# A fused decoder layer: scaling of x and its low part move from GpSimd and ScalarE to VectorE

## The chip, the cores and the metric

The kernel runs on all 8 cores of one Trainium2 chip. Each core computes 128 of the 1024 rows of the output and does the shared work (keys and values of all tokens) for itself; the cores exchange nothing. The metric is device time of the slowest core in microseconds (us), and lower is better. The median of 3 runs of the kernel before is 433.14 us (431.98 to 435.37).

## The reference

A decoder layer with two attention groups, both on a sequence of 1024 tokens of width 1024. What matters here is its start: a modulated norm of x, and the projections that read it.

```python
mod = jax.nn.silu(c) @ w_ada[l] + b_ada[l]
shift1, scale1, gate1, shift2, scale2, gate2 = [m[:, None, :] for m in jnp.split(mod, N_MOD, axis=-1)]

h = rms_norm(x, norm_attn[l]) * (1.0 + scale1) + shift1
proj = h @ w_in[l]
q_sb, k_sb, v_sb, c_q, c_kv, k_rope = jnp.split(proj, cuts, axis=-1)
...
x = x + gate1 * (mixed @ w_out[l])
h = rms_norm(x, norm_ffn[l]) * (1.0 + scale2) + shift2
ffn = (jax.nn.silu(h @ w_gate[l]) * (h @ w_up[l])) @ w_down[l]
x = x + gate2 * ffn
```

All is float32. The kernel gets that accuracy out of TensorE by splitting each operand into a rounded high part (fp32r) and the low part that is left, and adding three products: high with high, high with low, low with high.

## The kernel before

x lies transposed in SBUF: `x_in` is 128 partitions by 8 chunks `j` of the model width (KD = 8) by 1024 tokens. The tokens are worked in two halves of 512 (`BANK`), called half 0 and half 1. The head of the kernel, up to about 162 us, runs like this.

- **Norm.** ScalarE squares x (`squares`, L610), VectorE adds the squares of half 0 (L930, L932), GpSimd those of half 1 (`add_squares`, L488, L498). TensorE sums over partitions (`token_squares`), VectorE makes the mean (`token_means`, L923), GpSimd the inverse root (L473), VectorE a diagonal (`roots_diagonal`, L942), TensorE spreads it to all partitions (`spread_roots`, L1413), and ScalarE copies it to `bc` (`roots_out`, L615).
- **First modulation.** For each chunk j, 1 MB of `ada1` weights arrives. VectorE multiplies and adds 6 of its 8 pieces into `acc1` (L952, then five times L955), TensorE sums that and adds the other two pieces (`modulation(j)` on TensorE, L1422 and L1424, six matmuls of one column), VectorE adds the bias (L960) and makes the scale `a1` (L962). TensorE alternates between PSUM banks 6 and 7 for it.
- **Modulated x.** GpSimd multiplies x by `bc` in place (`normed_x`, L479). ScalarE then reads it twice: with scale and shift into the high part `hH` (L623), and with scale and shift back into `x_in` (L625). The low part `hL` is their difference, on VectorE for half 0 (`h_low`, L966) and on GpSimd for half 1 (L506).
- **Keys.** `keys(hf, kt)` on TensorE is 12 matmuls of 512 columns for chunk kt, and waits for `hL` of its chunk. In half 0 each `modulation` stands in TensorE's queue ahead of `keys` of an earlier chunk, with idle-filling matmuls (`warm`, L1398) between.
- **Second modulation.** 32 pieces of `ada2` (512 KB each) go through 4 slots; VectorE adds each into `acc2` (`ada2_step`, L1005 and L1008), and SyncE issues piece s when piece s - 4 is added. The slots and `acc2` lie where the values `VS` will be copied, so no value leaves PSUM before all 32 are added (`ada2_acc`).
- **Values, then queries.** Values take 192 matmuls of 512 columns into all 8 PSUM banks. The query projection that follows needs banks 0 and 1, so it waits until VS has been copied out of them: after the last `ada2_step`, one `split(6)` (weights, L907) and a copy (L1036).

Each engine takes its instructions in the order in which they are written, and waits at the first one that is not ready. VectorE's order at the end of half 0 is: `hL` of the last chunk, ten `ada2_step`, `split(2)`, `keys_low` 0 to 3 (L1014, which waits for ScalarE's `keys_high`), `split(3)`, two `ada2_step`, `keys_low` 4 to 7, and the other 20 steps. `keys_high` waits for all of `hL`, since KH lies on `x_in`.

Of the kernel before, what the change touches and what calls it, by code (L numbers as in the profile page):

```python
# [18 lines left out]
S = 1024  # L19
# [47 lines left out]
WARM = 24, 10, 4, 36, 20  # L67

WARM_KEYS = 12, 14, 4, 8
# [59 lines left out]
def build(nc, io):  # L129
# [143 lines left out]
    def pair(b):  # L273
# [5 lines left out]
        ada1_acc mod1_mm mod1_add a1_done hH_done h_done hH_b h_b hL_done hL_b trig_args trig_done masks ada2_acc w_h w_l pe_chunk k_mm k_h k_l q_mm cq_sq  # L279
# [69 lines left out]
    def _(sp):  # L349
# [101 lines left out]
    def _(pool):  # L451
# [23 lines left out]
        def normed_x(hf, j):  # L475

            c = slice(BANK * hf, BANK * (hf + 1))
            pool.wait_ge(sem["bc_copied"], hf + 1)
            G.tensor_tensor(x_in[:, j, c], x_in[:, j, c], bc[:, c], ALU.mult).then_inc(sem["xr_done"], 1)  # L479

        inverse_root(X_ROW, 4)

        def add_squares(n):

            pool.wait_ge(sem["x_sq"], n + 5)
            if n > 1:
                pool.wait_ge(sem["sq_add_b"], n - 1)
            G.tensor_tensor(sq_sum[:], sq_sum[:], sq[n % 2][:], ALU.add).then_inc(sem["sq_add_b"], 1)  # L488

        for j in range(KD):  # L490
            normed_x(0, j)
            if j == 2:
                add_squares(1)
            elif j == 4:
                add_squares(2)
                add_squares(3)
                pool.wait_ge(sem["sq_add_b"], 3)
                G.tensor_tensor(sq_sum[:, 0, :], sq_sum[:, 0, :], sq_sum[:, 1, :], ALU.add).then_inc(sem["sq_add_b"], 1)  # L498
        inverse_root(X_ROW, 4, 4)
        for j in range(KD + 3):  # L500
            if j < KD:
                normed_x(1, j)

            if j >= 3:
                pool.wait_ge(sem["h_b"], j - 2)
                G.tensor_tensor(hL[:, j - 3, BANK:S], x_in[:, j - 3, BANK:S], hH[:, j - 3, BANK:S], ALU.subtract).then_inc(sem["hL_b"], 1)  # L506
# [71 lines left out]
    def _(act):  # L578
# [38 lines left out]
        def modulated(hf, j):  # L617

            c = slice(BANK * hf, BANK * (hf + 1))
            act.wait_ge(sem["a1_done"], j + 1)  # L620
            act.wait_ge(sem["xr_done"], KD * hf + j + 1)
            high, full = (sem["hH_b"], sem["h_b"]) if hf else (sem["hH_done"], sem["h_done"])
            A(hH[:, j, c], x_in[:, j, c], ACT.Identity, scale=a1[:, j:j + 1], bias=mod1[:, j:j + 1]).then_inc(high, 1)  # L623
            act.wait_ge(high, j + 1)
            A(x_in[:, j, c], x_in[:, j, c], ACT.Identity, scale=a1[:, j:j + 1], bias=mod1[:, j:j + 1]).then_inc(full, 1)  # L625

        for n in range(4):
            squares(n)
        roots_out(0)
        split(0)  # L630
        for j in range(KD):
            modulated(0, j)
            if j == 1:
                squares(4)
                squares(5)
            elif j == 2:
                squares(6)
                squares(7)
            elif j == 3:
                split(1)  # L640
            elif j == 6:
                roots_out(1)
# [256 lines left out]
    def _(dve):  # L899
# [44 lines left out]
        def ada1_steps(j, k0, k1):  # L944

            a = acc1[j % 3]
            for k in range(k0, k1):
# [25 lines left out]
        ada1_steps(0, 4, N_SUMMED)  # L973
        modulation(0)
        split(0)
        h_low(0)
        ada1_steps(1, 0, N_SUMMED)

        ada1_steps(2, 0, N_SUMMED // 2)
        modulation(1)  # L980
        ada1_steps(2, N_SUMMED // 2, N_SUMMED)
        h_low(1)
        ada1_steps(3, 0, N_SUMMED)
        modulation(2)
        ada1_steps(4, 0, N_SUMMED)
        for j in range(2, KD):
            if j < KD - 1:
                modulation(j + 1)
            h_low(j)
            if j == 3:  # L990
                split(1)
            elif j == 4:
                token_means(1)
            elif j == 5:
                roots_diagonal(1)
            if j < KD - 3:
                ada1_steps(j + 3, 0, N_SUMMED)
# [384 lines left out]
    def _(pe):  # L1382
# [527 lines left out]
```

## Time and profile before

The profiled execution took 430.87 us; its slowest core, core 2, spans 429.1 us, and the other 1.8 us lie around the span. That is 2.3 us under the median of the runs.

| | before |
|---|---|
| median of 3 runs | 433.14 us |
| profiled execution, and its span | 430.87 us, 429.1 us |
| spans of the 8 cores | 418.9 to 429.1 us |
| mean granted TensorE clock, by core | 0.950 to 0.971 |
| busy share PE, DVE, ACT, POOL | 88%, 75%, 51%, 23% |

PE is TensorE, PEld its weight loads, DVE VectorE, ACT ScalarE, POOL GpSimd and SP SyncE, whose DMA issues are marked SPq. A granted clock of 1.00 is 2.4 GHz and 0.50 is 1.2 GHz. L12 is line 12 of the kernel. A matmul record shows a length that overlaps the next one, so a stretch of matmuls is measured from start to start.

### The profile page before, as it was taken

How to read it: one execution, taken by the hardware profiler on the slowest of the kernel's cores; microseconds unless marked ns; L12 is line 12 of the kernel's file. 1: busy time of each engine (PE TensorE's matmuls, PEld its weight loads, DVE VectorE, ACT ScalarE, POOL GpSimd, SP SyncE). 2: the span in 40 equal slices, each digit the busy share in tenths (PEclk: the TensorE clock that was granted, in tenths of full speed). 3: DMA queues.
4: the chain of work that ended last, by engine and by line, in shares of the span. 5: the costliest groups of instructions: out<-in, count | busy, mean ns of one | idle time of the engine just before them, and what ended most of it. 6: DMA issues, size and time to landing. Idle time of an engine off the chain costs nothing.

```text
span 429.1 us, 5176 instructions; the slowest of 8 cores (418.9 to 429.1 us)
## 1 busy us (share of the span) xinstructions
PE 379.3 (88%) x2019; PEld 317.7 (74%) x2019; DVE 320.5 (75%) x334; ACT 216.7 (51%) x269; POOL 98.9 (23%) x73
## 2 busy tenths in 40 slices
PE   0798879978899948999989797799988999999996
PEld 0577768756788837998877576788977788888884
DVE  0669995895957674357599969746867988889974
ACT  3133613835300122332676365766686677777860
POOL 1154631997000000200138637140000000000000
PEclk9988569999999986999999969999999999999999
DMA  6999751684388982321020000009299999999961
GB/s 182 339 341 331 239 179 72 198 269 122 97 262 258 312 297 65 115 99 54 26 76 0 0 2 1 2 5 320 118 275 309 340 345 342 343 349 346 338 245 49
DMA packets 16456, 82.18 MB, mean 192 GB/s; under 512 B 2096, under 2 KB 2224, under 8 KB 10032
## 3 DMA queue, kind: packets, MB, share of 16 engines
q1 hardware_dynamic: 16432, 81.86, 58.2%
q8 instruction: 16, 0.26, 0.3%
q14 instruction: 8, 0.07, 0.0%
HBM read 81.33 MB, written 0.52 MB: 191 GB/s over the span
## 4 chain that ended last, share of the span: by engine, by line
PE 50%; DVE 19%; DMA 10%; POOL 7%; issue 7%; ACT 4%; SPq 1%; POOLq 0%; DVEq 0%; ACTq 0%
PE ps L1390 12%; PE ps L1392 12%; PE ps L1391 12%; DMA ada<-ada 7%; POOL hL L506 4%; DVE acc L955 3%; POOL x_in L479 3%; PE ps L1514 3%; PE ps L1386 3%; DVE left L1155 2%; DMA x_in<-xT 2%; DVE beta L1161 2%; PE ps L1398 2%; DVE acc L1008 2%; DMA draw<-gu 2%
## 5 line engine op out<-in xcount | busy, mean ns | idle before, releaser
L911 DVE TENSOR_TENSOR dL<-draw,dH 128x2048 fp32r<-128x2048 f32 x36 | 81.1, 2288 | 10.5 <-ACT dH L595 10.5
L595 ACT ACTIVATE dH<-draw 128x2048 fp32r<-128x2048 f32 x36 | 67.5, 1914 | 6.6 <-DMA draw<-down 5.4
L1008 DVE SCALAR_TENSOR_TENSOR acc<-ada,silu_c,acc 128x1024 f32<-128x1024 f32 x28 | 41.0, 1490 | 14.6 <-DMA ada<-ada 14.6
L1390 PE MATMUL ps<-WH,hH 128*128 128x512 f32 (+1 forms) x128 | 46.6, 364 | 1.1 <-DVE KL L1014 1.1
L585 ACT ACTIVATE WH<-raw 128x2048 fp32r<-128x2048 f32 (+4 forms) x14 | 21.4, 1532 | 46.8 <-DMA raw<-w_q 38.2
L1391 PE MATMUL ps<-WL,hH 128*128 128x512 f32 (+1 forms) x128 | 44.7, 349 | 0.0
L1392 PE MATMUL ps<-WH,hL 128*128 128x512 f32 (+1 forms) x128 | 44.7, 349 | 0.0
L473 POOL TENSOR_TENSOR rms<-ms,nhalf 128x1 f32<-128x1 f32 (+3 forms) x12 | 17.8, 1481 | 109.2 <-DVE ms L923 102.7
L1390 PE MATMUL ps<-dH,h2H 128*128 128x512 f32 x88 | 35.4, 402 | 1.3 <-DVE h2L L1351 1.3
L1392 PE MATMUL ps<-dH,h2L 128*128 128x512 f32 x88 | 34.4, 391 | 0.0
L907 DVE TENSOR_TENSOR WL<-raw,WH 128x2048 fp32r<-128x2048 f32 (+4 forms) x13 | 25.1, 1929 | 12.5 <-ACT WH L585 12.5
L1391 PE MATMUL ps<-dL,h2H 128*128 128x512 f32 x88 | 34.3, 390 | 0.0
L1390 PE MATMUL ps<-hH,WH 128*128 128x512 f32 x64 | 28.5, 446 | 5.6 <-POOL hL L506 4.7
L623 ACT ACTIVATE hH<-x_in,mod,a 128x512 fp32r<-128x512 f32 x16 | 13.0, 812 | 39.0 <-DVE a L962 29.5
L1398 PE MATMUL ps<-mask_own,identb 128*128 128x256 bf16 x132 | 20.2, 318 | 12.8 <-ACT sq L610 12.8
L479 POOL TENSOR_TENSOR x_in<-x_in,bc 128x512 f32<-128x512 f32 x16 | 27.5, 1740 | 10.0 <-ACT bc L615 10.0
L955 DVE SCALAR_TENSOR_TENSOR acc<-ada,silu_c,acc 128x256 f32<-128x256 f32 x40 | 26.9, 672 | 1.3
L1390 PEld LDWEIGHTS ps<-WH,hH 128*128 128x128 f32 x128 | 24.0, 188 | 5.1 <-DVE KL L1014 1.5
L1398 PEld LDWEIGHTS ps<-mask_own,identb 128*128 128x128 bf16 x132 | 14.9, 117 | 17.4 <-issue 14.2
L1392 PE MATMUL ps<-hH,WL 128*128 128x512 f32 x64 | 27.1, 423 | 0.0
L1391 PE MATMUL ps<-hL,WH 128*128 128x512 f32 x64 | 27.0, 422 | 0.0
L1391 PEld LDWEIGHTS ps<-WL,hH 128*128 128x128 f32 x128 | 24.0, 188 | 3.5 <-issue 1.0
(274 smaller groups left out, 898.5 us busy)
## 6 DMA issues: line engine op xcount, KB each, us to landing
draw<-gu SPq DMA_DIRECT2D x22, 1024.0 KB, 12.6
ada<-ada SPq DMA_DIRECT2D x32, 512.0 KB, 6.0
draw<-down SPq DMA_DIRECT2D x11, 1024.0 KB, 14.7
ada<-ada SPq DMA_DIRECT2D x8, 1024.0 KB, 10.1
x_in<-xT SPq DMA_DIRECT2D x8, 512.0 KB, 9.5
draw<-wout SPq DMA_DIRECT2D x4, 1024.0 KB, 10.7
raw<-w_q SPq DMA_DIRECT2D x4, 896.0 KB, 8.6
raw<-w_k SPq DMA_DIRECT2D x2, 1024.0 KB, 13.3
```

Of the source, the lines that this page charges most:

```text
L473: G.tensor_tensor(rms[:, row, at0:at0 + n], ms[:, row, at0:at0 + n], nhalf[:, 0:n], ALU.pow).then_inc(sem["pow_done"], 1)
L479: G.tensor_tensor(x_in[:, j, c], x_in[:, j, c], bc[:, c], ALU.mult).then_inc(sem["xr_done"], 1)
L585: A(WH[s][:, 0:width(i)], raw[s][:, 0:width(i)], ACT.Copy).then_inc(sem["w_h"], 1)
L595: A(late_high(j)[:], draw[j % NR][:], ACT.Copy).then_inc(sem["d_h"], 1)
L907: V.tensor_tensor(WL[s][:, 0:width(i)], raw[s][:, 0:width(i)], WH[s][:, 0:width(i)], ALU.subtract).then_inc(sem["w_l"], 1)
L911: V.tensor_tensor(dL[j % NR][:], draw[j % NR][:], late_high(j)[:], ALU.subtract).then_inc(sem["d_l"], 1)
L955: V.scalar_tensor_tensor(a[:], ada1[j % 4][:, k, :, :], silu_c[:, k:k + 1], a[:], ALU.mult, ALU.add).then_inc(sem["ada1_acc"], 1)
L1008: V.scalar_tensor_tensor(a, ada2[c][:], silu_c[:, k:k + 1], a, ALU.mult, ALU.add).then_inc(sem["ada2_acc"], 1)
L1390: mm(out, lhs[0], rhs[0], start=first, stop=False, skip_group_check=shared)
L1391: mm(out, lhs[0], rhs[1], start=False, stop=False, skip_group_check=shared)
L1392: return mm(out, lhs[1], rhs[0], start=False, stop=last, skip_group_check=shared)
L1398: mm(ps[:, bank, 0:2 * P], identb[:], mask_own[:].rearrange("p k n -> p (k n)"), start=True, stop=True)
```

## The change

- **VectorE** now scales x: `scaled_x` multiplies `x_in` by `a1` and `bc` in one instruction, for both halves. It also makes `hL` for both halves, as x plus shift minus `hH`, in one instruction. It takes over `add_squares` of half 1 too. The accumulation of `ada1` stays, a whole row of 6 steps at a time.
- **ScalarE** makes only `hH` (one activation with the shift as bias); the second activation is gone.
- **GpSimd** keeps the two inverse roots and nothing else in the head.
- **TensorE**: `modulation(0)` comes before `spread_roots(0)`, `modulation(1)` after it, then `modulation(kt + 2)` behind `keys(0, kt)`. The `warm` matmuls between chunks (`WARM_KEYS`) are gone. All of `modulation` uses PSUM bank 7.
- **Loads**: half 1 of x is loaded after `ada1` 6, no longer among `ada1` 2 to 4.
- **VectorE after the halves**: `keys_low` 0 to 3 and `split(2)` come first, then 6 `ada2_step`, `keys_low` 4 to 7, and the other 26.

```diff
@@ SyncE
-        load_ada1(1)
-        load_ada1(2)
-        load_x(4)
-        load_x(5)
-        load_ada1(3)
-        load_ada1(4)
-        load_x(6)
-        load_x(7)
+        for j in range(1, 6):
+            load_ada1(j)
         load_early(1)
-        load_ada1(5)
         load_ada1(6)
+        for n in range(4, 8):
+            load_x(n)
         load_ada1(7)
@@ GpSimd
-        for j in range(KD):
-            normed_x(0, j)
...
         inverse_root(X_ROW, 4, 4)
-        for j in range(KD + 3):
-            if j < KD:
-                normed_x(1, j)
...
@@ ScalarE
-            act.wait_ge(sem["a1_done"], j + 1)
-            act.wait_ge(sem["xr_done"], KD * hf + j + 1)
-            high, full = (sem["hH_b"], sem["h_b"]) if hf else (sem["hH_done"], sem["h_done"])
-            A(hH[:, j, c], x_in[:, j, c], ACT.Identity, scale=a1[:, j:j + 1], bias=mod1[:, j:j + 1]).then_inc(high, 1)
-            act.wait_ge(high, j + 1)
-            A(x_in[:, j, c], x_in[:, j, c], ACT.Identity, scale=a1[:, j:j + 1], bias=mod1[:, j:j + 1]).then_inc(full, 1)
+            act.wait_ge(sem["xr_b"] if hf else sem["xr_done"], j + 1)
+            A(hH[:, j, c], x_in[:, j, c], ACT.Identity, bias=mod1[:, j:j + 1]).then_inc(sem["hH_b"] if hf else sem["hH_done"], 1)
@@ VectorE
+        def scaled_x(hf, j):
+            c = slice(BANK * hf, BANK * (hf + 1))
+            dve.wait_ge(sem["bc_copied"], hf + 1)
+            dve.wait_ge(sem["a1_done"], j + 1)
+            V.scalar_tensor_tensor(x_in[:, j, c], x_in[:, j, c], a1[:, j:j + 1], bc[:, c], ALU.mult, ALU.mult).then_inc(sem["xr_b"] if hf else sem["xr_done"], 1)
+        def h_low(hf, j):
+            c = slice(BANK * hf, BANK * (hf + 1))
+            high, low_part = (sem["hH_b"], sem["hL_b"]) if hf else (sem["hH_done"], sem["hL_done"])
+            dve.wait_ge(high, j + 1)
+            V.scalar_tensor_tensor(hL[:, j, c], x_in[:, j, c], mod1[:, j:j + 1], hH[:, j, c], ALU.add, ALU.subtract).then_inc(low_part, 1)
...
         dve.wait_ge(sem["silu_done"], 1)
-        ada1_steps(0, 0, 2)
+        ada1_row(0)
+        modulation(0)
         token_means(0)
-        ada1_steps(0, 2, 4)
         roots_diagonal(0)
...
+        ada1_row(1)
         split(0)
...
         modulation(1)
...
+        scaled_x(0, 0)
+        for j in range(KD):
+            if j + 2 < KD:
+                ada1_row(j + 2)
+            if j + 1 < KD:
+                scaled_x(0, j + 1)
+            h_low(0, j)
+            if j + 2 < KD:
+                modulation(j + 2)
+            if j == 2:
                 split(1)
             elif j == 4:
+                add_squares(1)
+            elif j == 5:
+                add_squares(2)
+                add_squares(3)
...
+        for j in range(KD):
+            if j + 1 < KD:
+                scaled_x(1, j + 1)
+            h_low(1, j)
...
-        for s in range(0, 10):
-            ada2_step(s)
-        split(2)
         for n in range(4):
             keys_low(n)
-        split(3)
-        for s in range(10, 12):
+        split(2)
+        for s in range(0, 6):
             ada2_step(s)
         for n in range(4, 8):
             keys_low(n)
-        for s in range(12, N_ADA2):
+        for s in range(6, N_ADA2):
@@ TensorE
-        warm(WARM[3])
-        keys(0, 0)
         modulation(1)
-        warm(WARM_KEYS[0], 5)
-        modulation(2)
-        keys(0, 1)
-        modulation(3)
...
+        warm(WARM[3], 0)
+        for kt in range(KD):
+            keys(0, kt)
+            if kt + 2 < KD:
                 modulation(kt + 2)
             if kt == 5:
+                token_squares(1)
+            elif kt == 6:
                 spread_roots(1)
```

**VectorE in half 0.** In the kernel before, around chunk 2, VectorE's order is this (acc1 has three buffers, the digit behind its name is the buffer; `hL` here is of chunk 2):

```order
L960 TENSOR_TENSOR mod1_62<-ps,cols_55 128x2 [waits mod1_mm]
L962 SCALAR_TENSOR_TENSOR a1_63<-mod1_62,cols_55 128x1 [waits mod1_add]
L966 TENSOR_TENSOR hL_105<-x_in_92,hH_104 128x512 [waits h_done]
L952 TENSOR_SCALAR acc12_95<-ada11_89,silu_c_61 128x256 [waits mod1_mm,ada1_in5]
L955 SCALAR_TENSOR_TENSOR acc12_95<-ada11_89,silu_c_61,acc12_95 128x256 [waits ada1_acc] x5
```

In the changed kernel, from `hL` of chunk 0 to `hL` of chunk 1:

```order
L936 SCALAR_TENSOR_TENSOR hL_105<-x_in_92,mod1_62,hH_104 128x512 [waits hH_done]
L920 TENSOR_TENSOR mod1_62<-ps,cols_55 128x2 [waits mod1_mm]
L922 SCALAR_TENSOR_TENSOR a1_63<-mod1_62,cols_55 128x1 [waits mod1_add]
L912 TENSOR_SCALAR acc10_93<-ada13_91,silu_c_61 128x256 [waits mod1_mm,ada1_in3]
L915 SCALAR_TENSOR_TENSOR acc10_93<-ada13_91,silu_c_61,acc10_93 128x256 [waits ada1_acc] x5
L929 SCALAR_TENSOR_TENSOR x_in_92<-x_in_92,a1_63,bc_101 128x512 [waits a1_done,bc_copied]
L936 SCALAR_TENSOR_TENSOR hL_105<-x_in_92,mod1_62,hH_104 128x512 [waits hH_done]
```

The bias and scale of a chunk (L960 and L962 before, L920 and L922 now) stood ahead of `hL`, and now stand behind it, with the whole next row of `ada1` behind them.

**TensorE in half 0.** Before, the modulation of a later chunk (L1422, L1424) stands ahead of the keys of chunk 2, the first of whose matmuls is L1390:

```order
L1398 MATMUL ps<-mask_own_52,identb_50 128x256 x14
L1422 MATMUL ps<-ones_51,acc11_94 128x1 [waits ada1_acc,a1_done]
L1424 MATMUL ps<-silu_c_61,ada10_88 128x1 x2
L1422 MATMUL ps<-ones_51,acc11_94 128x1
L1424 MATMUL ps<-silu_c_61,ada10_88 128x1 x2
L1390 MATMUL ps<-hH_104,WH0_84 128x512 [waits w_l,hL_done]
```

In the changed kernel, from the last matmuls of keys of chunk 0 to the first of chunk 1 (the matmuls of keys are L1370 to L1372 there, the modulation L1402 and L1404):

```order
L1371 MATMUL ps<-hL_105,WH0_84 128x512
L1372 MATMUL ps<-hH_104,WL0_80 128x512
L1402 MATMUL ps<-ones_51,acc12_95 128x1 [waits ada1_acc,a1_done]
L1404 MATMUL ps<-silu_c_61,ada12_90 128x1 x2
L1402 MATMUL ps<-ones_51,acc12_95 128x1
L1404 MATMUL ps<-silu_c_61,ada12_90 128x1 x2
L1370 MATMUL ps<-hH_104,WH0_84 128x512 [waits w_l,hL_done]
```

The modulation of chunk kt + 2 moved from ahead of a `keys` that waits for `hL` to behind one, and no `warm` stands beside it.

## Rows read from the trace of the kernel before

**Rows 1.** Chain of waits, start us, us, what: GpSimd's part of half 1.
```profile
74.96 5.96 POOL x_in L479 x4
...
97.12 8.02 POOL hL L506 x4
```
**Rows 2.** Chain of waits: the way to the query projection.
```profile
151.89 6.38 DMA ada<-ada
...
158.29 1.28 DVE acc L1008
...
162.16 10.26 PE ps L1514 x36
```
**Rows 3.** Windows: us, busy of each engine (instructions), PEclk, DMA share, GB/s.
```profile
119.00:158.50 39.50, 36.49 (x161) 29.88 (x160) 25.03 (x20) 5.11 (x3) 0.00 (x0) 0.99 0.91 286
...
345.00:400.00 55.00, 55.00 (x252) 45.02 (x251) 49.34 (x39) 41.29 (x39) 0.00 (x0) 1.00 1.00 345
```
**Rows 4.** Timeline of VectorE: start us, us, instruction, [idle before, releaser].
```profile
16.22 0.35 DVE L952 TENSOR_SCALAR acc<-ada,silu_c 128x256 f32<-128x256 f32 x1
...
18.78 0.16 DVE L923 TENSOR_SCALAR ms<-ps 128x4 f32<-128x4 f32 x1 [1.70 <-PE ps L1407]
...
20.26 0.69 DVE L942 TENSOR_TENSOR diag<-ident,rms 128x512 f32<-128x512 f32 x1 [0.40 <-POOL rms L473]
...
26.13 2.28 DVE L907 TENSOR_TENSOR WL<-raw,WH 128x2048 fp32r<-128x2048 f32 x1
...
30.01 0.34 DVE L952 TENSOR_SCALAR acc<-ada,silu_c 128x256 f32<-128x256 f32 x1
30.39 2.57 DVE L955 SCALAR_TENSOR_TENSOR acc<-ada,silu_c,acc 128x256 f32<-128x256 f32 x5
...
34.55 0.16 DVE L960 TENSOR_TENSOR mod<-ps,cols 128x2 f32<-128x2 f32 x1 [0.29 <-PE ps L1424]
```
**Rows 5.** Timeline of all engines, the same columns: a modulation and a chunk's keys on TensorE.
```profile
30.14 0.49 PE L1390 MATMUL ps<-hH,WH 128*128 128x512 f32 x1 [0.72 <-DVE hL L966]
...
33.01 0.38 PE L1422 MATMUL ps<-ones,acc 128*128 128x1 f32 x2
```
**Rows 6.** Chain of waits on TensorE in half 0, and the spreading of the roots.
```profile
58.78 0.56 PE ps L1422 x2
...
61.48 0.64 PE ps L1390
62.11 0.43 PE ps L1391
...
65.81 0.23 PE ps L1391
...
73.28 0.98 PE ps L1413 x2
```
**Rows 7.** Groups by form, VectorE, 108 to 160 us: count | busy us, mean ns | idle.
```profile
L1008 DVE SCALAR_TENSOR_TENSOR acc<-ada,silu_c,acc 128x1024 f32<-128x1024 f32 x22 | 27.7, 1283 | 14.5 <-DMA ada<-ada 14.4
```
**Rows 8.** Windows of 1 us, columns as in rows 3.
```profile
43.00:44.00 1.00, 0.00 (x0) 0.00 (x0) 1.00 (x2) 0.00 (x0) 0.76 (x1) 1.00 1.01 401
...
45.00:46.00 1.00, 1.00 (x7) 1.00 (x8) 0.93 (x3) 0.97 (x3) 0.00 (x0) 0.52 0.53 213
54.00:55.00 1.00, 1.00 (x4) 0.78 (x3) 1.00 (x1) 0.00 (x0) 1.00 (x2) 0.50 0.75 139
...
94.00:95.00 1.00, 0.06 (x1) 0.06 (x1) 1.00 (x1) 0.43 (x1) 1.00 (x2) 1.00 1.24 283
155.00:156.00 1.00, 0.49 (x3) 0.06 (x1) 0.59 (x2) 0.00 (x0) 0.00 (x0) 1.00 0.97 397
```
**Rows 9.** Timeline: the rounding of the first keys, and the first matmul of the values.
```profile
105.16 2.06 ACT L651 ACTIVATE KH<-ps 128x512 fp32r<-128x512 f32 x4 [4.47 <-POOL hL L506]
...
110.40 0.39 PE L1390 MATMUL ps<-WH,hH 128*128 128x512 f32 x1
```
**Rows 10.** Timeline of SyncE: the fifth to the eighteenth piece of `ada2`.
```profile
79.79 39.09 SPq L369 DMA_DIRECT2D ada<-ada  x14
```

More of the change, by code:

```diff
@@ L65 @@
 N_SUMMED = 6
-WARM = 24, 10, 4, 36, 20
-WARM_KEYS = 12, 14, 4, 8
+WARM = 24, 10, 4, 30, 20
 LOW_BANK = [2, 3, 4, 5, 0, 1, 6, 7]
@@ L942, in roots_diagonal, with ada1_row @@
             V.tensor_tensor(diag[hf][:], ident[:].unsqueeze(1).broadcast_to([P, 4, P]), rms[:, X_ROW, 4 * hf:4 * hf + 4].unsqueeze(2).broadcast_to([P, 4, P]), ALU.mult).then_inc(sem["diag_done"], 1)
-        def ada1_steps(j, k0, k1):
+        def ada1_row(j):
             a = acc1[j % 3]
-            for k in range(k0, k1):
+            for k in range(N_SUMMED):
                 if k == 0:
@@ new lines, in h_low, with add_squares @@
+        def h_low(hf, j):
[3 more added lines that the diff above has]
+            V.scalar_tensor_tensor(hL[:, j, c], x_in[:, j, c], mod1[:, j:j + 1], hH[:, j, c], ALU.add, ALU.subtract).then_inc(low_part, 1)
+        def add_squares(n):
+            dve.wait_ge(sem["x_sq"], n + 5)
+            if n > 1:
+                dve.wait_ge(sem["sq_add_b"], n - 1)
+            V.tensor_tensor(sq_sum[:], sq_sum[:], sq[n % 2][:], ALU.add).then_inc(sem["sq_add_b"], 1)
@@ L984, in _ @@
-        modulation(2)
[L985 to L990, printed above, removed]
+        scaled_x(0, 0)
[7 more added lines that the diff above has]
+                modulation(j + 2)
+            if j == 2:
                 split(1)
@@ L992, in _ @@
             elif j == 4:
-                token_means(1)
[L994 to L997, printed above, removed]
+                add_squares(1)
+            elif j == 5:
+                add_squares(2)
+                add_squares(3)
+                dve.wait_ge(sem["sq_add_b"], 3)
+                V.tensor_tensor(sq_sum[:, 0, :], sq_sum[:, 0, :], sq_sum[:, 1, :], ALU.add).then_inc(sem["sq_add_b"], 1)
+            elif j == 6:
+                token_means(1)
@@ L999, in ada2_step @@
+        roots_diagonal(1)
+        scaled_x(1, 0)
+        for j in range(KD):
+            if j + 1 < KD:
+                scaled_x(1, j + 1)
+            h_low(1, j)
         def ada2_step(s):
@@ L1025, in _ @@
             keys_low(n)
-        for s in range(12, N_ADA2):
+        for s in range(6, N_ADA2):
             ada2_step(s)
-            if s == 21:
+            if s == 12:
+                split(3)
+            elif s == 22:
                 split(4)
@@ L1415, in modulation @@
         def modulation(j):
-            if j >= 2:
-                pe.wait_ge(sem["a1_done"], j - 1)
+            if j:
+                pe.wait_ge(sem["a1_done"], j)
             pe.wait_ge(sem["ada1_acc"], N_SUMMED * (j + 1))
             for c in range(2):
-                out = ps[:, 6 + j % 2, c:c + 1]
+                out = ps[:, 7, c:c + 1]
                 mm(out, acc1[j % 3][:, c, :], ones[:, 0:1], start=(c == 0), stop=False, skip_group_check=True)
@@ L1440, in _ @@
         token_squares(0)
-        warm(WARM[1])
+        warm(WARM[1], 0)
+        modulation(0)
         spread_roots(0)
-        warm(WARM[2])
-        modulation(0)
-        warm(WARM[3])
-        keys(0, 0)
         modulation(1)
-        warm(WARM_KEYS[0], 5)
-        modulation(2)
-        keys(0, 1)
-        modulation(3)
-        warm(WARM_KEYS[1], 5)
-        for kt in range(2, KD):
-            if kt == 3:
-                warm(WARM_KEYS[2], 5)
-            elif kt == 4:
-                token_squares(1)
-                warm(WARM_KEYS[3], 5)
-            if kt < KD - 2:
+        warm(WARM[3], 0)
+        for kt in range(KD):
+            keys(0, kt)
+            if kt + 2 < KD:
                 modulation(kt + 2)
             if kt == 5:
+                token_squares(1)
+            elif kt == 6:
                 spread_roots(1)
-            keys(0, kt)
         pe.wait_ge(sem["a1_done"], KD)
```

46 lines of the change are left out of this document (7 added, 39 removed).

## Prediction

> **What bounds the kernel now.** I read the chain of waits of the head first, then the timeline of each engine there, then windows for the clock and the transfers, and last the groups by form for the price of one instruction. The head ends where the query projection starts, at 162.16 us [rows 2]; all that follows hangs on that moment, and the change touches nothing behind it.
>
> The reader is to see two bounds in a row. From 74.96 to 105.12 GpSimd sets the pace: it scales x and makes `hL` for the 8 chunks of half 1 in 30.2 us [rows 1]. Keys end and the values begin at 110.40 [rows 9]. The values then run without a wait worth naming to about 155.5 [rows 8]: 45.1 us for 192 matmuls, 0.235 each. But the queries don't follow at once. They wait until the last `ada2` piece has landed at 158.3, is added, and the values are copied, which is 3.9 us more [rows 2]. So the second bound is the stream of `ada2`: from 119.0 to 158.5 the queues moved 286 GB/s with a DMA share of 0.91, while VectorE was busy 25.03 of 39.5 us [rows 3]. The stream can run before that, because ten steps of `ada2` stand ahead of `keys_low` on VectorE: from 79.79 SyncE issues pieces 5 to 18 [rows 10]. The 28 pieces from the fifth on have thus about 78 us, and TensorE's work of half 1 and the values hides nearly all of it.
>
> **What the change removes.** GpSimd's 30.2 us of half 1 fall away, and 16 activations of ScalarE, which was not late. A step of 1024 columns on VectorE takes 1283 ns with GpSimd idle [rows 7], which it now is.
>
> **What it adds on VectorE.** Two instructions of three operands and 512 columns for each chunk and half. The trace has that form at 256 columns (five in 2.57 us, 0.51 each, [rows 4]) and at 1024 (1.28, [rows 7]); on the line between them 512 columns take 0.77, and the two-operand form of 512 columns takes 0.69 [rows 4]. I take 0.77. With ScalarE's activation between them these are no bound of their own in half 1: 1.54 us per chunk against TensorE's 12 x 0.235 = 2.8.
>
> **The start of half 0.** A row of `ada1` is 0.34 and five steps, 2.9 us [rows 4]. `modulation` costs 34.55 - 33.01 = 1.5 on TensorE up to VectorE's answer [rows 4, 5]. So row 0 from 16.22 to 19.1; ten `warm` and modulation 0 with its bias, to about 22; mean, root and diagonal, 20.26 - 18.78 + 0.7 = 2.2, to 24.2; row 1, to 27.1; `split(0)`, 2.3, to 29.4; then bias 0.3, scaled x 0.77, row 2 in 2.9, scaled x and `hL` 1.5: 34.9. In the kernel before that point was 30.1 [rows 5]. This costs 4.8 us.
>
> **The loop of half 0** is where the forecast is made. In the changed order VectorE waits, right behind `hL` of chunk j, for the modulation of chunk j + 2, and TensorE has that behind `keys(0, j)`, which waits for this very `hL`. Behind VectorE's wait stand the next row of `ada1`, the next scaled x and the next `hL`, and for that `hL` TensorE waits again. So the two engines take turns, and nothing of one lies beside the other. One turn of VectorE: bias 0.3, row 2.9, 0.77, 0.77, in all 4.7. One turn of TensorE at 2.4 GHz: keys 33.01 - 30.14 = 2.9 [rows 5] and modulation 1.5, in all 4.4. At 1.2 GHz: keys 12 x 0.43 = 5.1, modulation 61.48 - 58.78 = 2.7 [rows 6], in all 7.8. A period is 9.1 us at the one clock and 12.5 at the other.
>
> The clock: TensorE stands still 4.7 us in every period, and no `warm` fills it. After 1.7 us of idling around 43 it fell to 0.50 at 45 and was there still at 55, with TensorE busy all the while [rows 8]. Gaps of under 2 us in half 1 left it at 1.00 [rows 8]. Longer gaps in each period make me expect a fall in each, with a rise before the burst is over. I take 10.8, the middle. The page "TensorE: Matmul & The Clock Gate" of the Trainium skill, section "HAM oscillation — how this bites in real kernels", says that short bursts between long waits start slow every time, and so speaks against this change. Taken to the end, with all of each burst slow, it would make the period 12.5 us and give the rival "slow throughout" below.
>
> `hL` of chunk 5 ends five periods after chunk 0's, plus `split(1)` 2.3 and one sum of squares of 1024 columns, 1.25 (by [rows 7]): 34.9 + 54 + 3.55 = 92.5. `hL` of chunk 6 follows TensorE's turn of about 6.1, bias 0.3, the other sums 2 x 1.25 + 0.7, and 1.54, so 11.1 later. Call this moment H: 103.6 (93.4 at the fast clock, 113.8 at the slow one).
>
> **Half 1 and values.** Keys of chunk 6 take 2.9, the spreading of the roots 1 to 2 [rows 6], keys of chunk 7 2.9; meanwhile `bc` is copied and the first `hL` made. TensorE begins half 1 at H + 8 and runs through: 96 x 0.235 = 22.6, then 45.1 for the values. They end at H + 75.7. With nothing else, the queries would start at about 180, already 18 us later than before.
>
> **The stream of `ada2`.** VectorE's first `ada2_step` now stands behind all of half 1, behind `keys_low` 0 to 3 and `split(2)`. From H + 5.7 sixteen instructions of 0.77 lead to H + 18, KH and KL (the first KH started as soon as `hL` was complete at 105.16, [rows 9]) to H + 21, the split to H + 23.3, one step to H + 24.5. Then the fifth piece is issued, at 128 where it was 79.8 before. Behind it come 28 x 0.524 MB and three weight chunks of 0.917 MB, 17.4 MB; at 286 GB/s 61 us. Then 3.9 us to the queries: H + 89.4 = 193.0. That is 30.8 us after 162.16, and later than the values by 14.
>
> **The sum.** 429.1 + 30.8 = 459.9 of span, 461.7 with the 1.8 around it. The profiled execution lay 2.3 under the median of the runs, so 464 is the forecast. No term behind the queries: engines, clock and loads there follow from TensorE's progress, and it starts from an idle spell as before.
>
> **Rivals.**
> - *Slow throughout*: every burst at 1.2 GHz, H = 113.8, queries at 203.2, 474 us. For it: ten microseconds at 0.50 with TensorE busy [rows 8]. Against: keys in a row did bring the clock back, their spacing fell from 0.43 to 0.23 us at 65.8 [rows 6].
> - *Fast clock*: period 9.1, H = 93.4, queries at 182.8, 454 us. For it: the gaps of half 1 at 1.00. Against: these are less than half as long.
> - *A faster stream*: from 345 to 400 us the queues moved 345 GB/s [rows 3]; at that rate 17.4 MB take 50.5 us, the queries start at H + 78.9, and the time is 454; with the fast clock as well, 443. Against: those loads are larger pieces, with nine slots and not four.
> - *Not slower*: the alternation does not bite, since VectorE's new instructions overlap TensorE's turn. It decides where H + 78.9 falls to 162.2, at a period of about 7.1 us, and gives 433. The written order speaks against it: every wait in the loop leads to the next.
>
> **Chances.** The forecast (period 10 to 11.8, stream near 286 GB/s) 0.57; slow throughout 0.13; fast clock 0.09; faster stream 0.15; not slower 0.03; the rest 0.03 beyond the ends. The range takes in the forecast, slow throughout with 4 us for a slower stream, and either of the two at 454 with 5 us below: 449 to 478. Slower by over 1% (about what a measurement of this kernel can tell from no change) holds in all but "not slower": 0.95; within 1% 0.03; faster 0.02.
>
> **What would show it.** In the changed profile VectorE waits for TensorE ahead of the bias of chunks 2 to 7, about 4.4 to 7.8 us each, and TensorE for VectorE's `hL` 4.7 us each; keys of half 1 without waits; the first `ada2_step` near 127; the last landing near 189; queries near 193, with TensorE idle some 14 us ahead of them. Wrong would be the working if these waits are absent, if DMA stands idle after 128, or if VectorE, not a landing, is the last releaser of the queries.

## The result, and the profile after

The changed kernel takes 464.33 us in the median of 4 runs (463.96 to 464.72), the kernel before 432.75 us in 4 runs beside it (431.98 to 435.37). The ratio is 1.072, with a 95% interval from 1.067 to 1.077: slower by 7%. The profiled execution took 464.72 us; its slowest core, core 5, spans 462.9 us, and the other 1.8 lie around it.

In some runs of the experiments below the cores of one die had a lower granted clock (about 0.89 where the others had 0.95) and took longer; the runs that this clearly lengthened are left out of the times and ratios, and of experiment 6 no run is free of it.

First the page of the changed kernel: busy time of each engine, the row of TensorE's granted clock in 40 slices of 11.6 us, and two groups, the first of the three products of the keys (L1370) and the steps of `ada2` on VectorE (L989).

```profile
PE 381.2 (82%) x1971; PEld 320.1 (69%) x1971; DVE 317.6 (69%) x362; ACT 202.9 (44%) x253; POOL 47.2 (10%) x45
...
PEclk9958666668999998589999997999998999999999
...
L1370 PE MATMUL ps<-hH,WH 128*128 128x512 f32 x64 | 31.7, 496 | 27.4 <-DVE hL L936 27.1
L989 DVE SCALAR_TENSOR_TENSOR acc<-ada,silu_c,acc 128x1024 f32<-128x1024 f32 x28 | 35.5, 1283 | 18.0 <-DMA ada<-ada 17.8
```

TensorE's busy share fell from 88% to 82% and VectorE's from 75% to 69%: nobody is fuller than before, so the time went into waits. The clock is at 6 tenths in the five slices from 46 to 104 us, most of half 0, and the keys' first product waited 27.1 us for `hL`.

The next view is the timeline of VectorE in half 0, of core 5: start, duration, line, operation, and in brackets the idle time ahead of it with what ended it.

```profile
34.22 0.75 DVE L936 SCALAR_TENSOR_TENSOR hL<-x_in,mod,hH 128x512 fp32r<-128x512 f32 x1
39.32 0.16 DVE L920 TENSOR_TENSOR mod<-ps,cols 128x2 f32<-128x2 f32 x1 [4.36 <-PE ps L1404]
39.52 0.16 DVE L922 SCALAR_TENSOR_TENSOR a<-mod,cols 128x1 f32<-128x1 f32 x1
39.60 0.35 DVE L912 TENSOR_SCALAR acc<-ada,silu_c 128x256 f32<-128x256 f32 x1
39.99 2.57 DVE L915 SCALAR_TENSOR_TENSOR acc<-ada,silu_c,acc 128x256 f32<-128x256 f32 x5
42.47 0.75 DVE L929 SCALAR_TENSOR_TENSOR x_in<-x_in,a,bc 128x512 f32<-128x512 f32 x1
43.14 0.75 DVE L936 SCALAR_TENSOR_TENSOR hL<-x_in,mod,hH 128x512 fp32r<-128x512 f32 x1
50.83 0.16 DVE L920 TENSOR_TENSOR mod<-ps,cols 128x2 f32<-128x2 f32 x1 [6.95 <-PE ps L1404]
...
102.69 0.74 DVE L936 SCALAR_TENSOR_TENSOR hL<-x_in,mod,hH 128x512 fp32r<-128x512 f32 x1
```

This is one turn of VectorE, word for word as the order has it: bias, row of `ada1`, scaled x, `hL`, then a wait for TensorE's next modulation. The last of these `hL` here (chunk 6) ends at 103.4. TensorE's side of the same stretch, its timeline around the second turn:

```profile
35.02 0.50 PE L1370 MATMUL ps<-hH,WH 128*128 128x512 f32 x1 [0.58 <-DVE hL L936]
...
37.89 0.28 PE L1402 MATMUL ps<-ones,acc 128*128 128x1 f32 x2
...
43.94 0.79 PE L1370 MATMUL ps<-hH,WH 128*128 128x512 f32 x1 [4.65 <-DVE hL L936]
...
48.80 0.63 PE L1372 MATMUL ps<-hH,WL 128*128 128x512 f32 x1
49.22 0.42 PE L1402 MATMUL ps<-ones,acc 128*128 128x1 f32 x2
```

The first keys take 37.89 - 35.02 = 2.9 us and the second 49.22 - 43.94 = 5.3: the clock has fallen in the gap. The waits of the whole head, by who waited for whom (us in total, times, longest), and windows of TensorE alone (length, busy, instructions, granted clock, DMA share, GB/s) show that this goes on:

```profile
DVE mod L920 <- PE ps L1404: 39.9, 8, 7.0
PE ps L1370 <- DVE hL L936: 27.1, 6, 6.8
DVE acc L989 <- DMA ada<-ada: 17.8, 13, 3.8
PE ps L1484 <- DVE VS L1016: 15.8, 1, 15.8
```

```profile
41.00:42.00 1.00, 0.00 (x0) 1.00 0.33 74
43.00:44.00 1.00, 0.06 (x1) 0.50 1.31 385
48.00:49.00 1.00, 1.00 (x4) 0.50 1.05 305
50.00:51.00 1.00, 0.80 (x8) 1.00 1.03 356
58.00:59.00 1.00, 1.00 (x3) 0.50 1.03 434
66.00:67.00 1.00, 0.00 (x0) 0.50 0.46 184
```

Then half 1 and the stream. First SyncE's issue of the fifth `ada2` piece and what follows, then the chain of waits up to the queries, to be read beside [rows 2], then three windows with all engines (PE, PEld, DVE, ACT, POOL, each with its instructions, then clock, DMA share and GB/s):

```profile
128.17 25.37 SPq L367 DMA_DIRECT2D ada<-ada  x14
```

```profile
184.23 6.33 DMA ada<-ada
190.58 1.28 DVE acc L989
...
193.72 0.70 DVE VS L1016
...
194.46 10.00 PE ps L1484 x36
```

```profile
34.00:104.00 70.00, 39.21 (x157) 32.47 (x155) 30.70 (x61) 10.76 (x12) 0.00 (x0) 0.68 0.38 128
128.00:190.00 62.00, 50.35 (x221) 41.03 (x220) 44.46 (x38) 7.50 (x7) 0.00 (x0) 0.94 0.89 288
178.00:195.00 17.00, 1.16 (x4) 0.69 (x3) 13.93 (x13) 4.80 (x6) 0.00 (x0) 0.64 0.75 268
```

The fifth piece is issued at 128.17 and not at 79.79 [rows 10]. The last one lands at 190.6, and the queries start at 194.46 and not at 162.16 [rows 2], 32.3 us later. TensorE stood still for 15.8 us ahead of them. In the first window TensorE is busy 39 of 70 us, at a clock of 0.68.

### The profile page after: what moved, and what is told of

It is laid out like the page before. It is cut to its first block, busy times and chain, and to the rows that moved or that the text cites. A ratio compares the mean times of both kernels' runs of the same rounds, so it can differ in the third digit from the quotient of the medians.

```text
span 462.9 us, 5066 instructions; the slowest of 8 cores (454.0 to 462.9 us)
## 1 busy us (share of the span) xinstructions
PE 381.2 (82%) x1971; PEld 320.1 (69%) x1971; DVE 317.6 (69%) x362; ACT 202.9 (44%) x253; POOL 47.2 (10%) x45
## 4 chain that ended last, share of the span: by engine, by line
PE 54%; DVE 23%; DMA 12%; issue 7%; ACT 3%; SPq 1%; POOL 0%; POOLq 0%; DVEq 0%; ACTq 0%
PE ps L1370 14%; PE ps L1371 13%; PE ps L1372 13%; DMA ada<-ada 10%; DVE acc L915 3%; PE ps L1484 3%; PE ps L1366 3%; DVE left L1135 2%; DVE acc L989 2%; PE ps L1404 2%; DMA x_in<-xT 2%; DVE hL L936 2%; DVE beta L1141 2%; DVE x_in L929 2%; PE ps L1378 1%
## 5 line engine op out<-in xcount | busy, mean ns | idle before, releaser
L1370 PE MATMUL ps<-hH,WH 128*128 128x512 f32 x64 | 31.7, 496 | 27.4 <-DVE hL L936 27.1
L989 DVE SCALAR_TENSOR_TENSOR acc<-ada,silu_c,acc 128x1024 f32<-128x1024 f32 x28 | 35.5, 1283 | 18.0 <-DMA ada<-ada 17.8
L1370 PE MATMUL ps<-WH,hH 128*128 128x512 f32 (+1 forms) x128 | 46.6, 364 | 0.3 <-DVE KL L995 0.3
L1372 PE MATMUL ps<-WH,hL 128*128 128x512 f32 (+1 forms) x128 | 44.7, 349 | 0.0
L585 ACT ACTIVATE hH<-x_in,mod 128x512 fp32r<-128x512 f32 x16 | 11.5, 724 | 63.2 <-DVE x_in L929 63.2
L1370 PEld LDWEIGHTS ps<-hH,WH 128*128 128x128 f32 x64 | 15.2, 237 | 32.0 <-DVE hL L936 27.9
L1370 PE MATMUL ps<-dH,h2H 128*128 128x512 f32 x88 | 35.2, 400 | 1.3 <-DVE h2L L1331 1.3
L1372 PE MATMUL ps<-dH,h2L 128*128 128x512 f32 x88 | 34.4, 391 | 0.0
L1371 PE MATMUL ps<-hL,WH 128*128 128x512 f32 x64 | 30.0, 468 | 0.0
L1372 PE MATMUL ps<-hH,WL 128*128 128x512 f32 x64 | 29.6, 462 | 0.0
L867 DVE TENSOR_TENSOR WL<-raw,WH 128x2048 fp32r<-128x2048 f32 (+4 forms) x13 | 24.1, 1854 | 8.0 <-ACT WH L549 8.0
L920 DVE TENSOR_TENSOR mod<-ps,cols 128x2 f32<-128x2 f32 x8 | 1.3, 161 | 39.9 <-PE ps L1404 39.9
L1370 PEld LDWEIGHTS ps<-WH,hH 128*128 128x128 f32 x128 | 24.0, 188 | 4.2 <-issue 1.0
L1372 PEld LDWEIGHTS ps<-WH,hL 128*128 128x128 f32 x128 | 24.0, 188 | 2.5
L1378 PE MATMUL ps<-mask_own,identb 128*128 128x256 bf16 x84 | 13.8, 338 | 12.9 <-ACT sq L574 12.9
## 6 DMA issues: line engine op xcount, KB each, us to landing
draw<-gu SPq DMA_DIRECT2D x22, 1024.0 KB, 11.1
ada<-ada SPq DMA_DIRECT2D x8, 1024.0 KB, 10.6
draw<-wout SPq DMA_DIRECT2D x4, 1024.0 KB, 10.6
```

The source lines that it names most:

```text
L867: V.tensor_tensor(WL[s][:, 0:width(i)], raw[s][:, 0:width(i)], WH[s][:, 0:width(i)], ALU.subtract).then_inc(sem["w_l"], 1)
L989: V.scalar_tensor_tensor(a, ada2[c][:], silu_c[:, k:k + 1], a, ALU.mult, ALU.add).then_inc(sem["ada2_acc"], 1)
L1370: mm(out, lhs[0], rhs[0], start=first, stop=False, skip_group_check=shared)
L1371: mm(out, lhs[0], rhs[1], start=False, stop=False, skip_group_check=shared)
L1372: return mm(out, lhs[1], rhs[0], start=False, stop=last, skip_group_check=shared)
L1378: mm(ps[:, bank, 0:2 * P], identb[:], mask_own[:].rearrange("p k n -> p (k n)"), start=True, stop=True)
```

## The experiments

The runs were on several chips. The kernel before took 434.3 us at best on the chip of experiments 1, 3, 4 and 6, 435.1 on that of 2 and 9 and of the first series of 7, 430.5 on that of 5 and 8, and 432.9 on that of the second series of 7.

**1. Only the order on TensorE.** The modulation of chunk kt + 2 goes ahead of `keys(0, kt)`; all else stays as changed, the later squares, roots and loads of half 1 too.

```diff
-            keys(0, kt)
             if kt + 2 < KD:
                 modulation(kt + 2)
+            keys(0, kt)
```

> The changed kernel with one thing put back: on TensorE each modulation of chunk kt + 2 stands ahead of the keys of chunk kt again. My theory is that in the changed kernel VectorE and TensorE take turns, because VectorE waits for a modulation that stands behind keys which wait for VectorE. Then a period of half 0 falls from 10.7 us to VectorE's own 4.8, hL of chunk 6 comes near 67 us instead of 103, and the time falls by some 37 us to 427 us (424 to 433), a little under the kernel before. Rival: VectorE's new work (scaled x, low part, squares) is what costs; then a period stays above 9 us whatever the order, and the time stays above 455 us.

Measured: 432.4 to 438.8 us, 432.4 of them in the profiled execution, ratio to the kernel before 1.003 [0.994, 1.012]. Waits of 34 to 72 us, then SyncE's issue, and the start of the queries on TensorE's timeline:

```profile
DVE mod L920 <- PE ps L1404: 5.2, 6, 1.5
```

```profile
95.47 25.83 SPq L367 DMA_DIRECT2D ada<-ada  x14
```

```profile
161.61 1.11 PE L1484 MATMUL ps<-WH,hH 128*128 128x512 f32 x2 [16.15 <-DVE VS L1016]
```

Six waits of VectorE fell from 37.5 us to 5.2. `hL` of chunk 6 ended at 71.2, 32.2 us earlier than in the changed kernel; the fifth piece was issued 32.7 earlier and the queries started 32.9 earlier. One swap of two lines takes back all that the change cost. The rest of the change, then, is not what costs. Yet it gains nothing either, and the 427 us expected was missed: the values end 16.15 us ahead of the queries, at 145.5, ten earlier than the 155.5 of before, and the stream of `ada2` gives those ten back.

**2. `warm` matmuls in the gaps.** To price the clock alone, each gap of TensorE gets filling matmuls.

```diff
             if kt + 2 < KD:
                 modulation(kt + 2)
+                warm(34, 6)
```

> The changed kernel with 34 idle-filling matmuls of 256 columns (about 3.8 us at 2.4 GHz) behind each modulation in half 0, while TensorE waits for hL. It prices the clock. If the gaps cost the clock, it now stays at 1.00, each turn of TensorE takes 4.4 to 5 us and not 6.2 to 7, hL of chunk 6 comes 10 to 12 us sooner (near 92 us), and so does the end: 453 us, 1.047 times the kernel before. Rival: the fillers run past the moment hL is ready and delay the keys by what they save, or the clock is not the cause of the long turns: 460 to 468 us.

**The changed kernel again**, on the same chip, to compare with.

> The changed kernel itself once more, so that the others of this set are compared with it on one chip: 1.07 times the kernel before, 464 us; TensorE idle 4.7 us in each period of half 0, queries near 194 us.

Measured: 458.1 us in the median (457.0 to 458.9) against 467.3 (464.0 to 469.4) for the changed kernel again, so 9 us of the 11 expected; between the two profiled executions it is 6 (457.96 and 464.02), and their queries start at 187.5 and 195.1. The windows of TensorE (half 0 as a whole, then one part of it) show that the clock mostly held, and VectorE's waits in half 0 are still there:

```profile
34.00:104.00 70.00, 60.85 (x388) 0.93 0.42 129
66.00:78.00 12.00, 11.08 (x65) 0.84 0.24 89
```

```profile
DVE mod L920 <- PE ps L1404: 30.4, 6, 7.1
```

The clock is thus worth at least 6 to 9 of the 32 us, since the fillers kept it at 1.00 only up to 55 us. The fifth piece of `ada2` was issued 9.6 us earlier than in the changed kernel's new run (118.90 and 128.49). The larger part is taking turns as such: VectorE still waits 4.3 us in four of the six periods, for keys and a modulation at full speed.

**3. The stream, earlier.** One `ada2_step` behind each `h_low(1, j)`, as the gaps between them allow; `split(2)` next, two more steps between the two groups of `keys_low`.

```diff
             h_low(1, j)
+            ada2_step(j)
+        split(2)
...
-        split(2)
-        for s in range(0, 6):
-            ada2_step(s)
+        ada2_step(8)
+        ada2_step(9)
...
```

> The changed kernel with one ada2 step behind each low part of half 1 on VectorE, then split(2), and only then the low parts of the keys. Half 0 is as in the changed kernel. My theory is that the ada2 stream decides when the queries start, and that it starts late. Then the fifth piece is issued near 112 us instead of 128, the stream ends near 174, and the values (ending near 179) decide: queries near 181 instead of 194, and the time is 451 us (448 to 456). Rival: TensorE's values decide already and the stream is hidden, then nothing moves: 463 to 466 us.

Measured: 457.8 to 458.8 us, ratio 1.054 [1.051, 1.058]. The issue on SyncE, and two windows with all engines:

```profile
113.92 32.07 SPq L367 DMA_DIRECT2D ada<-ada  x14
```

```profile
114.00:146.00 32.00, 32.00 (x143) 26.46 (x142) 32.00 (x37) 12.40 (x16) 0.00 (x0) 1.00 0.68 216
146.00:184.00 38.00, 32.90 (x146) 26.90 (x144) 24.79 (x20) 5.11 (x3) 0.00 (x0) 0.99 0.97 303
```

The fifth piece came 14 us earlier, and the queries, at 187.9, only 6.6. The expectation missed, since it let the stream keep its length. In the first window VectorE is busy all 32 us, and as each piece waits for a slot that VectorE frees, the queues carry 216 GB/s. The stream took 70 us and not 62.

**4. The stream, later.** All 32 steps behind all `keys_low`, which come without a pause.

```diff
         split(2)
-        for s in range(0, 6):
-            ada2_step(s)
         for n in range(4, 8):
             keys_low(n)
-        for s in range(6, N_ADA2):
+        for s in range(0, N_ADA2):
             ada2_step(s)
```

> The changed kernel with all 32 ada2 steps behind the low parts of all eight key banks, where 6 stood ahead of the last four. A dose in the bad direction. If the stream decides, its fifth piece is issued near 137 us instead of 128.2, and all of this delay is seen: 473 us (470 to 475). Rival: the values decide; they would start a little earlier or as before, and the time stays at 463 to 466 us.

Measured: 476.5 us in the median (472.8 to 477.6), ratio 1.094 [1.080, 1.108]. The fifth piece is issued at 136.68, 8.5 us later than in the changed kernel, the queries start at 206.6, and TensorE waits 20.7 us for them. Later by 8.5 at the issue gives 12 in the time, of which the rest is a longer stream (66 us up to the last landing and not 62, some 3.9 ahead of the queries). The edit also delays the values, since `split(3)` stands behind the 13th step on VectorE and TensorE waits for it:

```profile
162.28 0.79 PE L1368 MATMUL ps<-WH,hH 128*128 128x512 f32 x1 [5.89 <-DVE WL L867]
```

The values end at 185.9, 7.3 later than in the changed kernel, and the wait of 20.7 us stands behind that. The stream decides last.

**5. Half the stream.** Only 16 of the 32 pieces are loaded, in the changed kernel. VectorE keeps its 32 steps and doesn't wait for the missing pieces, so the second modulation is not computed.

```diff
-            sp.dma_start(ada2[s % 4][:], io["ada2"][s]).then_inc(ada2_in[s % 4], 16)
+            if s < 16:
+                sp.dma_start(ada2[s % 4][:], io["ada2"][s]).then_inc(ada2_in[s % 4], 16)
...
```

> The changed kernel, with only the first 16 of the 32 ada2 pieces loaded; VectorE's 32 steps stay and read old data in the last 16, so the second modulation is not computed. Half of the stream's bytes are gone, no engine does less. If the stream is the last to release the queries in the changed kernel, then TensorE's wait ahead of them, 15.8 us, falls to about 2 (a copy and a split), the queries start near 181 us instead of 194.5, and the time is 13 us less: 451 to 454 us. Rival: VectorE's steps, held back by their late start, decide; they are all still there, the queries start at 190 or later and the time stays above 460 us.

Measured: 450.35 us in the median (449.5 to 450.7), ratio 1.044 [1.039, 1.049]. The wait ahead of the queries:

```profile
PE ps L1485 <- DVE VS L1017: 3.1, 1, 3.1
```

The queries start at 182.5, 3.1 us behind the values. So of the 32 us the stream's late start holds 12, and the rest of the path, by way of the values, the other 20. The values end at 179.4, 24 us later than before, but before the queries had waited 6.7 us for the stream. Both parts hang on the same moment, H of the prediction.

**6. Order and stream together** (experiments 1 and 3 in one kernel).

> Both edits together: modulation ahead of keys on TensorE, and the ada2 steps inside half 1 on VectorE. If the two costs are separate and add, hL of chunk 6 comes near 67 us, TensorE is the bound from half 1 to the queries, these start near 145 us, and the time is 416 us (412 to 422), under the kernel before by 4%. Rival: the transfers of x, ada1 and the first weights hold half 0 back once the engines are faster, and the time stays at 425 us or more.

Measured: 431.3 and 431.8 us, ratio 0.990 [0.976, 1.003]: not the 416 expected. In the profiled execution (431.6 us) cores 4 and 5 lay at a clock of 0.89 to 0.90 and span 429.8 and 427.3 us, while cores 0 to 3 lay at 0.95 and span 414.5 to 421.4. On core 0 the queries start at 150.4, after a wait of 7.2 us for the stream. What this version takes where all cores have 0.95 stays open; experiment 7 has such runs of a close relative.

**7. The same, with the weight chunks 1 and 2 of `w_q` asked for earlier in the stream.**

```diff
-            if s in (17, 22, 27):
-                load_early(I_Q + (17, 22, 27).index(s))
+            if s in (10, 14, 27):
+                load_early(I_Q + (10, 14, 27).index(s))
```

> The kernel with both edits (modulation ahead of keys, ada2 steps inside half 1), and the first two chunks of the query weights issued after ada2 pieces 10 and 14 instead of 17 and 22, into the stretch in which VectorE's pace leaves the queues idle. If the stream still decides there, it ends some 4 us earlier, queries start near 147 us, and the time is 0.965 of the kernel before (418 us). Rival: values decide already, or the chunks only push pieces back: 0.98 to 1.00, as with both edits alone.

> The kernel with both edits and the earlier query weights once more, in more rounds, for an interval of its ratio to the kernel before: 0.97 to 0.98. If the first measurement of it was the luck of one chip, the interval reaches 1.00.

Measured: first 423.3 and 425.0 against 435.1 of before (0.975; 0.965 expected); then, in six more runs on another chip, 419.9 to 424.6, median 421.15, against 432.9 (0.973; 0.97 to 0.98 expected). No interval comes with these, but all eight lie below 430.5, the fastest run of the kernel before on any chip. This version beats the kernel before by some 2.5%. Whether the earlier loads add to the two edits of experiment 6 is not shown. On the slowest core the stream takes 73 us in the first series and 68 in the second, and TensorE waits for it 11.9 and 6.7 us.

**8. Order, early start and half a stream**, to see the floor under the stream (experiment 6 with the edit of experiment 5, without that of experiment 7).

> Both edits (modulation ahead of keys, ada2 steps inside half 1), and again only the first 16 ada2 pieces loaded, so the second modulation is not computed. It shows what the new head would give with the stream hidden: queries when TensorE's values end and are copied, near 149 us (hL of chunk 6 near 71 us, plus 75.7 and the copy), where the complete kernel had them at 150 to 157 depending on the core, and all cores near one another: 414 to 419 us. Rival: VectorE or TensorE decides on the late cores, and the slowest stays at 424 us or more.

Measured: 415.4 to 415.7 us, ratio 0.964 [0.960, 0.967]. The queries start at 145.5, without a wait. Against 431 of before on this chip that is 16 us, where the best version has 12 on its own: the stream withholds about 4 to 6 us, an estimate across chips and with `w_q` asked for at other moments (415.6 and 421.15 us).

**9. The kernel before with half 1 alone on VectorE.** Half 0 stays as it was, with GpSimd and both activations. One `ada2_step` follows each `hL`, and the steps and splits behind half 1 stand as in experiment 3.

```diff
@@ VectorE, half 1
+            if j + 1 < KD:
+                scaled_x(j + 1)
+            dve.wait_ge(sem["hH_b"], j + 1)
+            V.scalar_tensor_tensor(hL[:, j, BANK:S], x_in[:, j, BANK:S], mod1[:, j:j + 1], hH[:, j, BANK:S], ALU.add, ALU.subtract).then_inc(sem["hL_b"], 1)
+            ada2_step(j)
...
```

> The kernel before, with its half 0 unchanged and only half 1 taken from the change: VectorE scales x and makes the low part, ScalarE rounds once, GpSimd does neither; one ada2 step behind each low part as in the early form. If the move off GpSimd is a gain by itself, keys of half 1 run without waits and end near 105 us instead of 110.4, the ada2 stream starts at 80 us as before but is no longer held up, queries start near 152 us instead of 162, and the time is 0.976 of the kernel before (423 us). Rival: VectorE with twice the work in half 1 becomes late, or the stream is as long as before: 0.99 to 1.02.

Measured: 425.9 and 428.1 us against 435.1 and 435.2, a ratio of 0.981 (0.976 expected). One window with all engines; then the steps of `ada1` on VectorE in half 0 beside GpSimd's work, on the timeline of core 0; then the group of the same steps in the changed kernel between 39 and 102 (busy, mean ns):

```profile
80.00:105.00 25.00, 25.00 (x112) 20.68 (x111) 24.56 (x31) 12.32 (x16) 0.00 (x0) 1.00 0.65 193
```

```profile
37.86 6.42 DVE L949 SCALAR_TENSOR_TENSOR acc<-ada,silu_c,acc 128x256 f32<-128x256 f32 x5
38.81 2.36 POOL L488 TENSOR_TENSOR sq_sum<-sq_sum,sq 128x1024 f32<-128x1024 f32 x1 [9.03 <-ACT sq L603]
41.13 2.87 POOL L479 TENSOR_TENSOR x_in<-x_in,bc 128x512 f32<-128x512 f32 x2
44.85 2.57 DVE L949 SCALAR_TENSOR_TENSOR acc<-ada,silu_c,acc 128x256 f32<-128x256 f32 x5
47.27 5.22 POOL L488 TENSOR_TENSOR sq_sum<-sq_sum,sq 128x1024 f32<-128x1024 f32 x2 [3.27 <-ACT sq L603]
```

```profile
L915 DVE SCALAR_TENSOR_TENSOR acc<-ada,silu_c,acc 128x256 f32<-128x256 f32 x25 | 12.1, 485 | 0.9
```

TensorE is busy 25 of 25 us where GpSimd had paced it, and the values start at 104.3 and not at 110.4 [rows 9]. The queries come at 157.3, 4.8 earlier than before and 5 later than expected: VectorE is full up to 105 us, and the stream of 28 pieces takes 73 us from 80.3 to 153.4. The move of half 1 from GpSimd to VectorE, with the steps of `ada2` spread through it, is a gain of 2%; what each of the two gives alone was not tried.

## Why the prediction was right, and where three terms slipped

The forecast was 464 us, and 464.33 was measured. Step by step:

- **The start of half 0**: 34.9 forecast, first keys at 35.02.
- **The new instruction**: 0.77 us taken from a line between 256 and 1024 columns, 0.75 measured.
- **The alternation**: forecast were waits of VectorE of 4.4 to 7.8 us ahead of chunks 2 to 7. They are 4.36, 6.95, 6.37, 6.61, 6.18 and 7.01. TensorE waited for `hL` 4.65 us three times, 6.84 with `split(1)` in the turn and 5.77 with a sum; 4.7 was forecast for the plain turn. Experiment 1 shows that the order causes it: with the modulation ahead of the keys these waits are 0.3 to 1.6 us.
- **The period**: `hL` starts at 34.22, 43.14, 54.65, 67.76, 78.93 and 90.80. Over five periods that is 56.6, less 2.2 for `split(1)` and 1.2 for a sum 53.2, so 10.6 each; 10.8 was taken. That was the middle of two estimates, and its closeness is partly luck: the first period is 8.9, since the burst in it still ran at full clock, and the other four are 11.1 in the mean. The reason given holds: in every gap the clock was down when the next keys began, they ran at 0.43 us, and it rose late in the burst or in the modulation behind it. The Trainium skill, "TensorE: Matmul & The Clock Gate", section "HAM oscillation — how this bites in real kernels", has each short burst between long waits start slow: the trace agrees for every burst from the second on (4.7 to 5.3 us of keys and not 2.9), but not to the rival's end, since the clock was back before the burst was over (window 50 to 51).
- **H**: 103.6 forecast, 103.4 measured. Two steps inside it cancel: `hL` of chunk 5 ended at 91.6 and not 92.5, and that of chunk 6 came 11.9 later and not 11.1. Half 1 began at 112.5 and not 111.6, since the copy of `bc` was waited for 3.65 us; its keys took 21.9 us and not 22.6, and the values' end, 178.6, was forecast at 179.3.
- **The stream**: issue of the fifth piece at 128.17 (128), 62.4 us up to the last landing (61), 288 GB/s (286), then 3.9 to the queries. A stream later than the values by 14 was forecast, and TensorE waited 15.8. Experiments 4 and 5 show that it decides last, and by about as much. The forecast's H + 89.4 also holds for experiment 1: its H of 71.2 gives 160.6, and the queries started at 161.6.

**Three terms were off, and they nearly cancel.** The first is the stream: the sum gave the queries 193.0, they started at 194.5, and nearly all of these 1.5 us is its 62.4 us for 61. The second is "no term behind the queries": from their start to the end of the span it was 429.1 - 162.2 = 266.9 before, and 462.9 - 194.5 = 268.4 now, 1.5 more. The two traces show where. Each has a wait of TensorE ahead of the product of `dH` and `mixH`, 157.7 us behind the start of the queries before and 158.0 now. Here is that matmul, with the window of 4 us from it (TensorE alone), first before and then changed:

```profile
319.90 0.50 PE L1390 MATMUL ps<-dH,mixH 128*128 128x512 f32 x1 [1.33 <-DVE mixL L1275]
319.90:323.90 4.00, 4.00 (x22) 1.00 1.01 311
```

```profile
352.42 0.51 PE L1370 MATMUL ps<-dH,mixH 128*128 128x512 f32 x1 [1.85 <-DVE mixL L1255]
352.42:356.42 4.00, 4.00 (x11) 0.62 1.02 317
```

Behind the wait the clock had fallen, half as many matmuls fit into the window, and 10 us further on the changed kernel is 1.8 us behind where it was 0.2. So TensorE's clock there did not simply follow from its progress. Only core 5 shows this dip; over all eight cores the stretch behind the queries grew from 265.9 to 267.2 us in the mean, and why it did on the others stays open. So the profiled execution took 464.7 where the sum had 461.7. Against that stands the third term, the 2.3 us by which the median of before lay above its profiled execution: it was carried over as if it belonged to the kernel, while now the median is 0.4 below. So some 3 us of the closeness of 464 are luck.

**Of the rivals**, "slow throughout" would have needed periods of 12.5, and "fast clock" 9.1; the first period alone was 8.9. "Not slower" names the point from which it decides, a period of about 7.1 us. Experiment 1 has periods of 4.9 to 6.1 us, without `split(1)` and the sums, and comes out level with before, since its stream ran at the rate of before and not at the 345 GB/s which that rival counted with. That rival was the right picture of another order, not of this one. "A faster stream" found nothing for it: the changed kernel's ran at 288 GB/s.

**What the expectations missed** was above all the stream. Those for experiments 3, 6, 7 and 9 had the queries too early, since they moved the end of the stream along with its start; that for experiment 1 had H at 67 and not 71.2 and a time of 427. The stream took 62 us in the changed kernel and in experiment 1, 65 and 66 in experiments 2 and 4, but 68 to 73 where VectorE had `hL`, the low parts of the keys and the splits to make between the steps. Why it differs between the cores (in experiment 7 TensorE waits for it 4.1 to 11.9 us on the eight cores of the first series) stays open.

**Where the time went**, then: 32 us at the start of the queries, all by way of H. With half the stream 20 remain, which come by way of the values; the stream's start behind H adds 12. Within the loop the clock is worth at least 6 to 9, and the rest is two engines that wait for each other in turn, 37.5 us of waits on one side and 27.1 on the other. GpSimd's 30.2 us [rows 1] did go away, as the diff says, and half 1 did get faster by it (keys in 21.9 us without a wait), but half 0 paid more than that.

## What to carry to other kernels

Where an engine works through its queue in order, put the short instructions that another engine waits for ahead of the long ones that themselves wait for that engine. In the other order the two engines take turns, and the sum of both turns is paid for every step. When such a loop gets longer, look next at what starts behind it: here a stream of loads paced by four slots began 48 us late and cost another 12. And a stream whose slots an engine frees is as fast as that engine has time for it, so its length in one version is not its length in another.

## What the runs showed of the hardware

- **The clock.** After a dense burst at 1.00 TensorE stood idle from 39.3 and was granted 1.00 still at 41 to 42, but 0.50 at 43 to 44. It came back to 1.00 at 50 to 51, after six us of keys and modulation, and in the next burst not yet at 58 to 59. So the first turn was cheap and the next was not: the first periods are 8.9 and 11.5. The length of the idle time alone does not tell a fall: ahead of `dH` x `mixH` the clock fell behind 1.85 us of it on core 5 of the changed kernel, while core 7 of the kernel before was granted 1.00 in the 4 us behind 1.97 us.
- **VectorE beside GpSimd.** Five steps of three operands and 256 columns took 6.42 us while GpSimd worked and 2.57 us in its pause from 44.0 to 47.3 (experiment 9, core 0): 1.28 us each and 0.51. With GpSimd idle throughout they stay at 485 ns (the changed kernel). The Trainium skill, "SBUF — State Buffer", section "Who interferes with whom", says that a VectorE instruction with two inputs in SBUF contends with a GpSimd instruction that reads SBUF; these rows agree. In half 0 of the changed kernel the steps stand in VectorE's turn, where nothing of TensorE's hides them, so each period would be longer by some 3.8 us had GpSimd still been at work beside them (an estimate: 6.42 - 2.57).
- **Moving the loads of x** behind `ada1` 6 cost nothing that shows: no wait of VectorE for `ada1` or of ScalarE for x appears in half 0 of the changed kernel.
